# The eight tiles of the split activations moved apart by 32 bytes each in SBUF

## The edit

The stride from one tile to the next in `h_hi` and `h_lo` becomes 264 elements (1056 bytes) in place of 256 (1024 bytes). The last 8 elements of a row are not used. A tile itself stays 1024 contiguous bytes per partition, and every instruction reads and writes the same elements. Tile k lies 32 k bytes further on than before. What is allocated after `h_hi` and `h_lo`, `w_hi` and `w_lo` among it, moves by 512 bytes. To make room, the input of the lambda terms of differential attention, 2048 bytes per partition, is no buffer of its own any more; it takes the place of `z_sb`, which is written only later. It is read once, near the beginning.

```diff
-        h_hi = sb("h_hi", [P, KT, S], F32R)
-        h_lo = sb("h_lo", [P, KT, S], F32R)
+        h_hi = sb("h_hi", [P, KT, S + 8], F32R)[:, :, 0:S]
+        h_lo = sb("h_lo", [P, KT, S + 8], F32R)[:, :, 0:S]
         cum = sb("cum", [P, 8])
         wend = sb("wend", [P, 4])
         w_hi = sb("w_hi", [P, PART_DOWN + 1, D], F32R)
         w_lo = sb("w_lo", [P, PART_DOWN + 1, D], F32R)
         const = sb("const", [P, table_dram.shape[1]])
         ada_bias = pcol[:, 2:4, :].rearrange("p n c -> p (n c)")
-        lam_in = sb("lam_in", [P, DEPTH, 4, 64])
+        lam_in = z_sb[:, :, :].rearrange("p l (n c) -> p l n c", n=4)
```

## What the kernel has to compute

```python
D_MODEL = 1024
SEQ = 256
...
        a = rms_norm(h, attn_norm[i])
        proj = a @ w_in[i]
...
        f = rms_norm(h, ffn_norm[i])
        h = h + (jax.nn.silu(f @ w_ffn_gate[i]) * (f @ w_ffn_up[i])) @ w_ffn_down[i]
        h = h + jax.nn.sigmoid(h @ ple_w_gate[i]) * (p[i] @ ple_w_proj[i])
...
        h = modulate(rms_norm_2(x, norm_gain[i, 1]), sh2, sc2)
        x = x + g2 * swiglu(h, ffn_w_gate[i], ffn_w_up[i], ffn_w_down[i])
```

## Where the time went without the edit

| | |
|---|---|
| time, median of 3 runs | 2239.13 us (2238.23 to 2242.41) |
| the profiled execution's own time | 2245.8 us |
| its span in the trace | 2244.0 us |
| mean granted TensorE clock | 0.986 |
| busy: PE (matmuls) | 2139.9 us, 95% |
| busy: PEld (weight loads) | 2032.7 us, 91% |
| busy: DVE (VectorE) | 1565.3 us, 70% |
| busy: ACT (ScalarE) | 1161.0 us, 52% |
| DMA, mean over the span | 195 GB/s |
| share of PE in the chain that ended last | 82% |

### One profiled run, no edit

How to read it: one execution, slowest core, us unless ns; L and a number is a source line. 1 busy time by engine, 2 the same in 40 slices (tenths; PEclk the granted TensorE clock), 3 DMA queues, 4 the chain that set the end, 5 groups by cost and what they waited for, 6 DMA issues and landing times.

```text
span 2244.0 us, 44682 instructions
## 1 busy us (share of the span) xinstructions
PE 2139.9 (95%) x17278; PEld 2032.7 (91%) x17278; DVE 1565.3 (70%) x2508; ACT 1161.0 (52%) x2163; POOL 0.2 (0%) x4
## 2 busy tenths in 40 slices
PE   7899999999999999998999999999898999998999
PEld 6788899987889999897999887999787999898999
DVE  6586788756857887666887666788677885665554
ACT  4455554545455455565454545455465545665443
POOL 0000000000000000000000000000000000000000
PEclk9999999999999999999999999999999999999999
DMA  5554599845445998543999443899434996543665
GB/s 151 133 155 142 167 306 307 253 114 130 135 132 190 311 305 247 150 128 96 309 307 283 130 141 105 274 307 303 109 104 147 312 307 200 153 119 101 187 181 149
DMA packets 546489, 436.49 MB, mean 195 GB/s; under 512 B 27680, under 2 KB 472264, under 8 KB 546248
## 3 DMA queue, kind: packets, MB, share of 16 engines
q1 hardware_dynamic: 545208, 433.16, 63.8%
q10 hardware_dynamic: 1168, 1.77, 0.2%
HBM read 433.82 MB, written 1.05 MB: 194 GB/s over the span
## 4 chain that ended last, share of the span: by engine, by line
PE 82%; DVE 8%; ACT 5%; issue 1%; DMA 1%; DVEq 1%; SPq 1%; ACTq 0%
PE bank L718 13%; PE bank L719 13%; PE bank L720 13%; PE acc L718 8%; PE acc L719 7%; PE acc L720 7%; PE bank L936 2%; PE bank L1258 2%; ACT w_hi L1389 1%; DVE w_lo L1931 1%; PE bank L946 1%; PE bank L787 1%; PE bank L788 1%; PE bank L791 1%; PE bank L728 1%
## 5 line engine op out<-in xcount | busy, mean ns | idle before, releaser
L1389 ACT ACTIVATE w_hi<-wslot 128x1024 fp32r<-128x1024 f32 x606 | 628.0, 1055 | 504.3 <-PE acc L720 218.8
L718 PE MATMUL bank<-h_hi,w_hi 128*128 128x256 f32 x2784 | 791.6, 284 | 16.3 <-DVE w_lo L1922 7.6
L720 PE MATMUL bank<-h_hi,w_lo 128*128 128x256 f32 x2784 | 777.6, 279 | 0.0
L719 PE MATMUL bank<-h_lo,w_hi 128*128 128x256 f32 x2784 | 777.6, 279 | 0.0
L1931 DVE TENSOR_TENSOR w_lo<-wslot,w_hi 128x1024 fp32r<-128x1024 f32 x412 | 493.1, 1220 | 193.6 <-ACT w_hi L1389 193.1
L718 PEld LDWEIGHTS bank<-h_hi,w_hi 128*128 128x128 f32 x2784 | 529.9, 190 | 31.6 <-DVE w_lo L1922 13.4
L719 PEld LDWEIGHTS bank<-h_lo,w_hi 128*128 128x128 f32 x2784 | 524.5, 188 | 2.2 <-issue 1.7
L720 PEld LDWEIGHTS bank<-h_hi,w_lo 128*128 128x128 f32 x2784 | 523.9, 188 | 0.0
L718 PE MATMUL acc<-mid_hi,w_hi 128*128 128x256 f32 x1120 | 319.4, 285 | 7.3 <-DVE mid_lo L2467 4.0
L719 PE MATMUL acc<-mid_lo,w_hi 128*128 128x256 f32 x1120 | 313.8, 280 | 0.0
L720 PE MATMUL acc<-mid_hi,w_lo 128*128 128x256 f32 x1120 | 313.8, 280 | 0.0
(11 more groups left out here) (293 smaller groups left out, 3030.4 us busy)
## 6 DMA issues: line engine op xcount, KB each, us to landing
wslot<-in_ada_w_dram SPq DMA_DIRECT2D x192, 512.0 KB, 5.9
wslot<-in_ffn_w_gate_dram SPq DMA_DIRECT2D x88, 512.0 KB, 4.9
wslot<-in_ffn_w_up_dram SPq DMA_DIRECT2D x88, 512.0 KB, 5.5
wslot<-in_ffn_w_down_dram SPq DMA_DIRECT2D x88, 512.0 KB, 4.1
wslot<-in_w_in_dram SPq DMA_DIRECT2D x72, 512.0 KB, 5.3
wslot<-in_sb_w_in_dram SPq DMA_DIRECT2D x48, 512.0 KB, 5.0
wslot<-in_w_ffn_gate_dram SPq DMA_DIRECT2D x44, 512.0 KB, 5.0
wslot<-in_w_ffn_up_dram SPq DMA_DIRECT2D x44, 512.0 KB, 5.5
```

Of the source, the lines that this page charges most:

```text
L718: pe.matmul(dst, w_hi[:, w, cols], hi, start=start, stop=False, skip_group_check=True)
L719: pe.matmul(dst, w_hi[:, w, cols], lo, start=False, stop=False, skip_group_check=True)
L720: return pe.matmul(dst, w_lo[:, w, cols], hi, start=False, stop=stop, skip_group_check=True)
L1389: return act.activation(dst, src, ACT.Copy)
```

## A guess before measuring

The prediction took TensorE to bound the kernel, busy for 95% of the span. With no cost from the layout of h or the lambda loads, its sum was zero: 2239 us, with a range of 2229 to 2246 us.

## On the chip

Slower: a run takes 1.1% more time than it did.

The kernel takes 2263.05 us (2259.6 to 2264.28, 4 runs) where that of before, run beside it, takes 2238.68 us (2234.03 to 2242.41, 4 runs). The ratio is 1.0107 with a 95% interval of [1.0085, 1.013]: slower by about 24 us. The forecast was no change, 2239 us with 2229 to 2246, so the time lies outside the range, on the slower side.

A forecast was written before the change was run, and what follows sets the result against it.

The forecast's parts named there:

- That the matmuls on h bound the kernel, and that nothing but addresses can act: Whole kernel: TensorE busy 95% of the span; the change acts only through SBUF addresses read or written at the same time.
- The 8352 of them that the forecast counted: Lines 718 to 720: 3 x 2784 matmuls on h; one nanosecond each would give 8.4 us, 0.37%.
- They don't: FFNs: matmuls on h 117.9 ns apart, on mid 117.5; attention: y 113.3, h 113.5; so h is not slower.
- the term of zero: Matmuls on h: the old layout costs nothing, so the sum of the change's effects is zero.
- the step from 113 to 118 ns: Attention against FFNs: the matmul distance follows the stage, not the tile, so the layout of h is hardly its cause.
- The way to the slower side: Matmuls on h: a start off a 64-byte line costs 1 ns on odd tiles, 4 us, 2243 us; slower chance 0.14.
- The way to the faster side: FFNs: new offsets loosen an SBUF clash; half of 8352 matmuls gain 4.4 ns, 18 us, 2221 us; faster chance 0.19.
- The lambda input in another buffer: Start of the kernel: the small loads of lambda land in another buffer and cost nothing more.

The follow-up runs named there:

- the measurement of rates: Program of only 256-column matmuls with their weight loads, the kernel's whole computation left out, 26 sections of layouts; steady distances 113.3 to 120.0 ns.

## Afterwards

### Why the prediction was wrong

**The main cause.** (Here h stands for the split activations `h_hi` and `h_lo`, mid for `mid_hi` and `mid_lo`; matmuls are called close when less than 130 ns lie between their starts.) While TensorE streams one tile of activations, it loads the next weight tile. In the trace of before, wherever matmuls on h are close, the next one's weight load starts 1 to 5 ns behind the start of the matmul ahead in all but a few of 9811 cases:

```profile
501.59 0.28 PE L718 MATMUL bank<-h_hi,w_hi 128*128 128x256 f32 x1
501.59 0.19 PEld L719 LDWEIGHTS bank<-h_lo,w_hi 128*128 128x128 f32 x1
501.70 0.28 PE L719 MATMUL bank<-h_lo,w_hi 128*128 128x256 f32 x1
```

The distance between the two in SBUF, taken modulo 256 bytes, sets how soon the next matmul starts: in a program of nothing but matmuls and weight loads, with both operands at eight offsets each, all 32 bursts with a difference of 32 bytes went at 118.3 ns from start to start and all with 64 bytes at 120.0 ns, whatever the two offsets, and 22 of 32 with no difference at 113.3 ns. In the kernel before, every tile of h stood at the same distance, and matmuls on h followed each other every 113.3 or every 117.8 ns. With the tiles 32 bytes further on from one to the next, seven of eight stand at other distances. Measured one at a time in such a program, a tile moved by 32, 64, 96, 128, 160, 192 and 224 bytes gives 118.3, 120.0, 116.9, 117.8, 120.0, 119.0 and 118.8 ns (means of the bursts). With 116.0 for the unmoved tile, about its mean in the changed kernel, that averages 118.35 ns, and the trace of the changed kernel has 118.4 ns where before it has 116.0. The whole layout of the change, in the program of matmuls alone, gives 118.2 to 118.3 ns. For some 9750 close matmuls 2.4 ns are 23.4 us; the matmuls on h lose 23.8 us. With the new stride alone and every base at its old place in 1024 bytes the kernel took 2262.78 us; with the new bases and the old stride 2243.4 us against 2240.84 us.

Two agreements in these numbers are closer than the account earns. Tile by tile the averaging does not hold: tiles 1 to 7 have means of 117.7, 118.7, 119.5, 119.2, 118.8, 119.4 and 117.7 ns in the changed kernel, so a tile's rate seems to depend on its neighbours as well (argued, not tested), and the same averaging for tiles 1088 bytes apart gives 118.2 ns where three bursts of four had 117.2. And the medians differ by 24 us although mid gives some back: without a gap, 18 of 70 stretches of 24 matmuls on mid ran at the faster rate before, 20 with the new bases alone, and all 70 both in the changed kernel and with the new stride alone. Stride alone against bases alone, h loses 21.6 us, mid gains 3.8 us, and the medians are 19.4 us apart.

**That the matmuls on h bound the kernel, and that nothing but addresses can act: right.** PE was busy for 95% of the span and is for 96%, the instructions are the same, and the loss is found in the distances between matmuls. The 8352 of them that the forecast counted were too few: 10032 matmuls read h, so one nanosecond each is 10 us and not 8.4 us.

**That matmuls on h follow each other no more slowly than those on mid and y ("They don't"), so that the layout costs nothing and the sum is zero: wrong.** This is the step that failed. It was argued that a layout that costs must make the matmuls on h slower than those on a tile at a fixed address, and that they were equally fast. The numbers were right. But they only say that h was no worse placed than mid and y; they say nothing on what another layout would do. All three stood at the same distance from the weights modulo 256 bytes, so the comparison never varied the one thing that counts. The change did, and in place of the term of zero the matmuls on h lost 23.8 us, going from 116.0 to 118.4 ns each.

**That the step from 113 to 118 ns follows the stage, not the tile: half right.** It does not follow the tile. But it does not belong to the stage either: of 113 stretches of 48 matmuls on h in the FFNs before, 33 ran at the faster rate. With matmuls and weight loads alone, the same 48 matmuls on the same tile ran at 113.3 ns in one burst and at 117.8 ns in another, by how the burst began. Both rates belong to the old distance. The change took the faster one away, and the share of close matmuls on h at 114 ns or less fell from 40% to 5%.

**The way to the slower side, 1 ns on the odd tiles off a 64-byte line, 4 us: right in sign only.** Even tiles are slow too: by itself, a tile moved by 64 bytes ran at 120.0 ns. With all eight tiles 32 bytes further on and the weights in place the kernel took 2259.56 us; with mid, y, h and the weights all 32 bytes further on it took 2226.18 us. So a line of 64 bytes has no part in it.

**The way to the faster side, a clash in SBUF behind the 118 ns that new offsets loosen: it did not come with this change.** A faster rate was there to be won, 2226.18 us with mid, y, h and the weights all 32 bytes further on. That this is near the 2221 us that the forecast gave for half of 8352 matmuls gaining 4.4 ns is in part luck: in the profiles the 9771 close matmuls on h gained 1.3 ns on average, about 13 us, and those on mid 7.4 us in all. Whether a clash in SBUF lies behind either rate was not shown.

**The lambda input in another buffer, no cost: right within the noise.** The kernel with only the bases moved has it as well, with a ratio to before of 1.0013 [0.9999, 1.0028].

The Trainium skill, in TensorE: Matmul & The Clock Gate, under "Step-by-step: what each phase is for", says that the streamed operand and the weight load have read ports of their own in SBUF, and that "Loading the next tile's weights doesn't steal SBUF read bandwidth from the running matmul." The runs here show that the load and the running matmul are not independent at every placing: with no other engine at work, matmuls with their loads followed each other every 113.3 ns at one distance and every 120.0 ns at another. Whether it is read bandwidth that is lost, they do not show.

### What to carry to other kernels

In a stream of matmuls, each with a weight load of its own, place all tiles that are streamed at the distance from the weight tiles, modulo 256 bytes, at which the faster rate is met, and pad tiles by multiples of 256 bytes if at all. The same distance for all is not enough: with all eight tiles 32 bytes further on the kernel took 2259.56 us. In the programs of matmuls alone the good distance had the weights 64 bytes further on than the activations. Tiles 1280 bytes apart did no harm there; with 1040, 1056, 1088 and 1152 bytes no burst reached 113.3 ns. When rates agree among groups of instructions, ask which property all of them share before calling it harmless, and read matmuls by the distance between starts: a loss of 2.4 ns each was 1% of the time here and hardly showed in durations of 279 and 281 ns.

### What the hardware showed that was not expected

- The steady distance of 256-column float32r matmuls, each with a 128-column weight load, ran from 113.3 to 120.0 ns by the operands' places alone, at a granted clock of 0.999 in the measurement of rates.
- At the best distance there are two steady rates, 113.3 and 117.8 ns. Which one a burst settles on depends on what comes just ahead of it, and it stays there for the rest of the burst; in the kernel before, none of 113 stretches of 48 matmuls lies between 113.4 and 117.8 ns. With both operands moved alike from where they stood, the faster one is met more or less often: in one burst of four unmoved, in two of four with both moved by 32 bytes, and in all four with both moved by 96, 160 or 224 bytes.
- A slower stream can speed up the one behind it: with h at 118.2 to 118.6 ns, the stretches on mid that alternate with it were at 113.6 to 113.8 ns in 70 of 70 cases, against 18 of 70 at 113.3 ns before.
- With all operands 32 bytes further on the kernel ran between 2217.99 and 2235.89 us, a spread of 18 us, where the kernel before had 8 us beside it. A mix of two rates that differs from run to run would do that; it was not measured by itself.
- Left open: whether the kernel's own distance is 64 bytes as in the programs of matmuls alone, what in SBUF or in TensorE's reads repeats every 256 bytes, and why 32 bytes for all operands bring the faster rate so much more often in the kernel.
